# Expert gathers: the v rows of a block issued one loop turn later on the GpSimd queue

## The diff under test

In GpSimd's loop the v gathers of turn b are those of block b-2 instead of b-1. Nothing else is different: the number of gathers, their slots, their semaphores and the number of turns (TICKS = TOTAL + 2 = 194) stay. The order is u(b), v(b-1) before and u(b), v(b-2) after; the last turns become v(190) alone and v(191) alone, where it was v(191) alone and an empty one.

```diff
@@ -546,8 +546,8 @@
                             pool.wait_ge(dot_done, WB * (b - RING) + j + 1)
                         k = b % RING * WB + j
                         gather(table_u, uslot[k], WB * b + j, u_in[k])
-                c = b - 1
-                if 0 <= c < TOTAL:
+                c = b - 2
+                if c >= 0:
                     for j in range(WB):
                         if c >= RING:
                             pool.wait_ge(v_used, WB * (c - RING) + j + 1)
```

## The program it belongs to

```python
# t = 384 tokens, PEER_HEADS = 8, PEER_TOPK = 16, D_MODEL = 1024, float32
ug = u[expert]                                   # (t, 8, 16, 1024)
vg = v[expert]
act = gelu(einsum('td,thkd->thk', xb, ug))
out = einsum('thk,thkd->td', gate * act, vg)
```

## Baseline

| | before |
|---|---|
| median of 3 runs | 1926.3 us (1919.3 to 1931.83) |
| the profiled execution | 1919.3 us, span 1917.3 us |
| PE / DVE / ACT / POOL busy | 78% / 57% / 24% / 43% of the span |
| gathers (software queue) | 402.88 MB, 56.2% of the DMA engines' span |
| weights and the rest (hardware queue) | 220.96 MB, 33.0% |
| chain that ended last | PE 46%, DVE 14%, POOL 12%, DMA 12%, issue 8%, ACT 5% |

### One profiled run, no edit

How to read it: one execution, slowest core, us unless ns; L and a number is a source line. 1 busy time by engine, 2 the same in 40 slices (tenths; PEclk the granted TensorE clock), 3 DMA queues, 4 the chain that set the end, 5 groups by cost and what they waited for, 6 DMA issues and landing times.

```text
span 1917.3 us, 20831 instructions
## 1 busy us (share of the span) xinstructions
PE 1499.4 (78%) x7541; PEld 706.3 (37%) x7541; DVE 1086.0 (57%) x2812; ACT 456.4 (24%) x1105; POOL 828.8 (43%) x776
## 2 busy tenths in 40 slices
PE   8989898889989677868989897767778865556654
PEld 7544565337533223433456332223333411111111
DVE  3422286157665553944667664666924788744444
ACT  1122423011112333331222114342321222211111
POOL 0000000025332576754455323665724577777774
PEclk9999878999999768889998998789888986665667
DMA  9985354779999999999999997999899999999996
GB/s 297 323 263 176 110 165 140 266 249 402 398 395 337 316 336 359 372 335 398 388 387 401 398 389 278 332 331 378 307 320 359 361 342 366 362 366 366 367 353 256
DMA packets 248789, 625.16 MB, mean 326 GB/s; under 512 B 17748, under 2 KB 55828, under 8 KB 248504
## 3 DMA queue, kind: packets, MB, share of 16 engines
q0 software_dynamic: 110736, 402.88, 56.2%
q1 hardware_dynamic: 137952, 220.96, 33.0%
HBM read 611.55 MB, written 12.23 MB: 325 GB/s over the span
## 4 chain that ended last, share of the span: by engine, by line
PE 46%; DVE 14%; POOL 12%; DMA 12%; issue 8%; ACT 5%; another core or an unknown queue 2%; SPq 1%; POOLq 0%; DVEq 0%; ACTq 0%
PE bank L617 24%; POOL BIG L537 12%; PE bank L574 8%; DMA wbuf<-in_w_in_dram 7%; PE bank L680 6%; DVE BIG L1353 4%; DMA BIG<-in_peer_v_dram,BIG 4%; ACT BIG L1027 3%; PE bank L657 3%; ACT L1027 1%; DVE BIG L1623 1%; DVE BIG L1595 1%; DMA BIG<-in_peer_u_dram,BIG 1%; PE bank L905 1%
## 5 line engine op out<-in xcount | busy, mean ns | idle before, releaser
L574 PE MATMUL bank<-BIG 64*64 64x512 f32 x3072 | 519.5, 780 | 242.7 <-DMA BIG<-in_peer_v_dram,BIG 122.6
L537 POOL DMA_INDIRECT BIG<-in_peer_u_dram,BIG x384 | 415.5, 1082 | 547.3 <-DVEq L1748 422.5
L537 POOL DMA_INDIRECT BIG<-in_peer_v_dram,BIG x384 | 410.3, 1069 | 521.3 <-PE bank L574 408.2
L617 PE MATMUL bank<-wbuf,BIG 128*128 128x512 f32 x1152 | 526.9, 613 | 27.9 <-DMA wbuf<-in_w_in_dram 22.9
L1353 DVE CUSTOM_DVE_ANT_0 BIG<-BIG 128x1024 f32<-128x1024 f32 x384 | 459.5, 1222 | 148.2 <-DMA BIG<-in_peer_u_dram,BIG 136.3
L617 PEld LDWEIGHTS bank<-wbuf,BIG 128*128 128x128 f32 x1152 | 219.9, 196 | 328.2 <-issue 308.4
L574 PEld LDWEIGHTS bank<-BIG 64*64 64x64 f32 x3072 | 121.5, 160 | 585.2 <-issue 422.3
L1027 ACT ACTIVATE BIG<-bank 128x512 f32<-128x512 f32 (+5 forms) x231 | 118.4, 539 | 669.2 <-PE bank L617 331.9
L1027 ACT ACTIVATE BIG<-cst,small 128x64 f32<-128x64 f32 x384 | 111.9, 339 | 317.0 <-DVE small L1348 228.4
L657 PE MATMUL bank<-cst,BIG 128*128 128x128 f32 (+3 forms) x531 | 93.0, 329 | 70.8 <-DVE BIG L1664 20.0
L680 PE MATMUL bank<-BIG,wbuf 128*128 128x128 f32 x1152 | 138.7, 284 | 10.0 <-DMA wbuf<-in_w_in_dram 7.9
(11 more groups left out here) (161 smaller groups left out, 966.0 us busy)
## 6 DMA issues: line engine op xcount, KB each, us to landing
wbuf<-in_w_in_dram SPq DMA_DIRECT2D x108, 1024.0 KB
wbuf<-in_w_ssm_br_dram SPq DMA_DIRECT2D x24, 1024.0 KB
wbuf<-in_peer_wq_dram SPq DMA_DIRECT2D x24, 1024.0 KB
wbuf<-in_w_attn_br_dram SPq DMA_DIRECT2D x12, 1024.0 KB
wbuf<-in_w_out_dram SPq DMA_DIRECT2D x12, 1024.0 KB
BIG<-in_state_ssm_dram SPq DMA_DIRECT2D x16, 512.0 KB, 6.4
out_s_ssm_dram<-BIG SPq DMA_DIRECT2D x16, 512.0 KB, 3.8
BIG<-in_peer_u_dram,BIG POOLq DMA_INDIRECT x384
```

What stands on the lines that cost most here:

```text
L537: pool.indirect_dma_start(slot, None, table, bass.IndirectOffsetOnAxis(ap=eidx[:, col:col + 1], axis=0)).then_inc(done, 16)
L574: last = mm(acc[i][64 * half:64 * half + 64, :], dg[rows, :], vslot[k][rows, 512 * half:512 * half + 512], start=False, stop=False, skip_g ...
L617: last = mm(dst[:, :], lhs[:, HALF * h + k, :], w[:, k, :], start=(first and h + k == 0), stop=(end and h == 1 and k == HALF - 1))
```

## Measured

Change in run time: +0.63%.

| | before | after |
|---|---|---|
| median of 20 runs | 1926.73 us (1914.16 to 1940.21) | 1942.89 us (1920.91 to 1955.48) |
| ratio after to before, 95% interval | | 1.0063 [1.0043, 1.0083] |
| span of the profiled execution | 1917.3 us | 1930.5 us |

By the ratio the change costs 0.0063 x 1926.7 = 12 us, by the medians 16 us. The kernel is slower, by less than 1%.

A forecast was written before the change was run, and what follows sets the result against it. TensorE's in-order program was taken to pace the ticks between the mixers, and gathers the tail, with DMA engines 96% busy. The sum was 1926 - 3 - 3 + 2 = 1922 us, 1904 to 1940 eight times in ten.

The forecast's parts named there:

- v at the same moment where the ring holds GpSimd: Between the mixers, where full v slots hold GpSimd (356.7 us waiting for TensorE), v waits for the same tick, issued no later.
- One u block later, 2.1 us and more, where nothing holds it: Where GpSimd runs free, v is issued one u block later, 2 x 1.05 = 2.1 us and more.
- VectorE's 23.3 us of waiting for u, worth 3 us: Between the mixers, earlier u can win at most VectorE's 23.3 us of waiting, mostly off the path; counted 2 to 4 us.
- The tail gains 3 us and loses 1: At the end, GpSimd's 14.0 us behind TensorE mostly goes, counted 3 us; three last v blocks cost perhaps 1 us.
- The strongest way to the other side: Late v stalls TensorE before mixer work, its 20.9 us wait doubles on the path: about 1947 us; over 1% slower 0.16.

## Looking back

### Why the prediction was wrong

The prediction was 1922 us, 4 us faster, with 1904 to 1940 us as its range. The kernel took 1942.89 us in the median, 16 us more than before, and was slower, 1.0063 [1.0043, 1.0083].

**The main cause.** GpSimd issues all gathers from one program, and the change puts two u gathers with their wait for VectorE ahead of every v pair. So v rows were asked for 5.3 us after their slot was free instead of 2.2 us, and TensorE, which takes them in program order between its mixer matmuls, waited 71.6 us for them between 400 and 1700 us instead of 47.3 us. VectorE's wait for u fell from 44.4 to 12.1 us, and no time came back by it. The proof that the order costs time is a pair of kernels that hold a u block and a v block behind the same two waits, for VectorE's dot products and TensorE's products, and then issue both: with u issued first the kernel took 1.0125 [1.0094, 1.0155] of the time before, with v first 1.0037 [1.0011, 1.0064]. That the time is lost through late v rows and not through early u rows is read from the waits, and not shown apart from it, since the swap moves both.

**"v at the same moment where the ring holds GpSimd": wrong, and this is the step that failed.** The step said that between the mixers v waits for the same product of TensorE as before, and so is issued at the same moment. It rested on a wait of GpSimd for VectorE of only 7.1 us against 356.7 us for TensorE. But a wait is booked to what ended it. In the kernel before, u's wait for VectorE came behind v's wait for TensorE and had mostly run out by then. With u moved ahead it became visible, 253.8 us from 500 to 1500 us, and v stood behind it. In the changed order the v gathers of block c stand behind the dot products of block c-1. In the trace of before these ended later than the products that free the v slots of block c in 74 of the 116 blocks from 16 to 131, by 1.5 us on average if the other blocks count as nothing; that could have been read beforehand. Adding this wait alone to the order before gave 1.0037 [1.0011, 1.0064].

**"One u block later, 2.1 us and more, where nothing holds it": near in size, but priced at nearly nothing.** It came from 1.05 us a gather; the trace has a further 0.30 us between two gathers. The mean time from free slot to issue grew by 5.3 - 2.2 = 3.1 us, by this and the wait for VectorE together. The sum gave 2 us for later v rows and the last turns together. With one u gather instead of two moved ahead of v the kernel already measured 1.0040 [1.0017, 1.0064], about 8 us.

**"VectorE's 23.3 us of waiting for u, worth 3 us": the wait went, the gain did not come.** The line is no longer there from 500 to 1500 us. The prediction's reason for so small a gain was that an earlier u could only take the place of other transfers. The room for more was small: the gathers' queue and the weights' queue together hold the 16 DMA engines 56.2 + 33.0 = 89.2% of the span before. The Trainium skill, "DMA: Bandwidth & Descriptors", section "Issuing engines are not separate DMA queues", has it that DMAs started by different engines run on the same 16 DMA engines and interleave. By that rule the trace agrees: GpSimd issued the gathers, SyncE the weights, and the share of the same 16 engines was 1.00 between 745 and 1000 us before. No run shows that u's earliness was harmful by itself: with u in the changed order also waiting for the v slot, so that it came 3.4 instead of 2.0 us after its own slot was free, the kernel was slower still, 1.0125 against 1.0063.

**"The tail gains 3 us and loses 1": nothing happened there.** GpSimd's wait for TensorE fell from 14.0 to 5.3 us, and the time from the last signal that expert numbers are ready to the end was 268.1 us before and 268.3 us after, in one trace each. With the order before put back from block 150 on the kernel took 1.0094 [1.0068, 1.0120] of the time before.

**The strongest way to the other side named what happened, with its size too large.** It let v land behind u of a later block and TensorE's 20.9 us of waiting for v from 500 to 1500 us double, all on the path. That wait rose to 32.7 us, by 11.8 us, and the measured loss is 12 us by the ratio and 16 us by the medians instead of 21. That 11.8 and 12 agree is luck and no one to one rule: between 400 and 1700 us the wait rose by 24.3 us, and there it was 74.1 us in the kernel with one u gather ahead of v, at 1.0040, and 74.0 us in the one of the pair above that issues u first, at 1.0125.

**Open.** Why these last two differ by 0.8% at the same wait was not settled. In the slower one TensorE's matmuls wait more for weights (13.3 and 11.9 us in the two largest such lines from 400 to 1700 us, against 12.3 and 10.1 us), which explains little of it. In the changed kernel, what share of the loss comes from v standing behind u's wait for VectorE, and what share from the two u gathers issued ahead of it, can't be split exactly, since u moves in each of the kernels as well. A loss through bandwidth that early u rows take is not excluded either: a v gather of blocks 16 to 131 took 7.4 us to land instead of 6.6 us, though that can also come from the u rows asked for just ahead of it.

### What to carry to other kernels

In a queue that issues in program order, moving one request ahead of another puts the second behind the first one's wait; before doing so, compare when the two conditions become true, since the profile books a wait to the last condition and hides the others behind it (7.1 us before the change, 253.8 us after it, for the same condition). When one issuer feeds two consumers, slack taken from one is given to the other. Here 32.3 us less waiting on VectorE went with 24.3 us more on TensorE, and the kernel was slower. Shifting v one block the other way, directly behind its own u, took TensorE's wait for v down to 0.8 us, raised VectorE's wait for u to 107.1 us, and gave 1.0095. Ask which consumer carries the rest of the program before moving slack.

### What the runs showed of the hardware

The profile's share of a wait in a queue with several waits says little about what stands behind it: the line of GpSimd waiting for VectorE went from 7.1 to 253.8 us (500 to 1500 us) and the line of GpSimd waiting for TensorE from 356.7 to 94.3 us, with the same 768 gathers and the same work of VectorE (busy 1086.0 and 1085.2 us). And identical code differs between executions: the first expert numbers, ahead of all gathers, came at 413.7 us in the trace of before, at 417.4 us in that of the changed kernel, and at 422.5 us in that of a kernel in which u also waited for the v slot.
